# The fourth expert's first weight unit of layer two kept in dead residual and gate rows, and loaded ahead of the third expert's down weights

### What is the reference?

```python
def grouped_moe(h, router_w, router_bias, w1, w3, w2):
    ...
    out = jnp.zeros_like(h)
    for e in range(N_EXPERTS):
        he = (jax.nn.silu(h @ w1[e]) * (h @ w3[e])) @ w2[e]
        out = out + combine[:, e:e + 1] * he
    return out

for l in range(DEPTH):
    last = l == DEPTH - 1
    ...
    h2 = modulate(rmsnorm(x, g_ffn[l]), mod[:, 3, None], mod[:, 4, None])
    if last:
        tokens = h2.reshape(B * S, D)
    ...
    y = grouped_moe(tokens, router_w, router_bias, w1[l], w3[l], w2[l])
    x = x + mod[:, 5, None] * y[:B * S].reshape(B, S, D)
```

### Which lines change?

The residual rows `X` and the gate rows `gate` become two parts of one tensor, `XG`, so that the context tiles of `X` and `gate` lie side by side and make one unit of 2 MB, `spare`. In layer two alone, the fourth expert's w1 (expert 3) goes there in place of its ring slot, which stays empty for that turn; its load waits for the last normed row (`h2_done`) and no longer for a slot. The order of the loads becomes: third expert's w1, w3; fourth expert's w1; third expert's w2; fourth expert's w3, w2. The landing that each of them waits for is changed to suit. TensorE reads `spare` in that expert's up products.

```diff
--- before.py
+++ after.py
@@ -342,9 +342,10 @@
 
 
         ring = sb("ring", [P, RING, KD, CHUNK])
-        X = sb("X", [P, TILES, D])
         HT = sb("HT", [P, KD, TOK])
-        gate = sb("gate", [P, 2, D])
+        XG = sb("XG", [P, TILES + 2, D])
+        X = XG[:, 0:TILES]
+        gate = XG[:, TILES:TILES + 2]
         cst = sb("cst", [P, C_W])
         SC = sb("SC", [P, KD, 32])
         PC = sb("PC", [P, DEPTH, ROWS_N])
@@ -627,6 +628,12 @@
 
             return ring[:, x] if x < RING else extra[x - RING].rearrange("p (k n) -> p k n", k=KD)
 
+        def is_spare(l, e, turn, w):
+
+            return l == DEPTH - 1 and isinstance(turn, int) and (e, w) == (GROUPS, 0)
+
+        spare = XG[:, 2:TILES + 2].rearrange("p t d -> p (t d)").rearrange("p (k n) -> p k n", k=KD)
+
         def unit_of_ada(x):
 
             return ring[:, x].rearrange("p k n -> p (k n)").rearrange("p (k n) -> p k n", k=2)
@@ -708,40 +715,56 @@
                         src = w_in_v[l, :, :, IN_COL[name[0]] * CHUNK:(IN_COL[name[0]] + 1) * CHUNK]
                     load(l, name, src)
 
-                def load_expert(e, turn, at_e):
-
-                    for w, x in enumerate(expert_slots(l, e)):
-                        if isinstance(turn, int) and e == 1 and w == 0 and l == 0:
+                def load_expert(e, turn, at_e, which=(0, 1, 2)):
+
+                    peeled, last = isinstance(turn, int), l == DEPTH - 1
+                    for w in which:
+                        x = expert_slots(l, e)[w]
+                        if peeled and e == 1 and w == 0 and l == 0:
 
                             sp.wait_ge(h2_done[l], routed(l) // P)
-                        if isinstance(turn, int) and e == 2 and w == 0:
+                        if peeled and e == 2 and w == 0:
 
                             sp.wait_ge(x_add[l], routed(l) // P)
-                        if isinstance(turn, int) and e == 2 and w == (1 if l < DEPTH - 1 else 2):
+                        if peeled and e == 2 and w == (2 if last else 1):
 
 
                             sp.wait_ge(pl_done, l + 1)
                             sp.wait_ge(h2_out[l], 16 * (routed(l) // P))
                             sp.wait_ge(gath[l][0], 16)
                         n = expert_uses(l, e, x, turn)
-                        if not (isinstance(turn, int) and e < 2):
-
-                            y, ey = (expert_slots(l, e - 1)[w + 1], e - 1) if w < 2 else (expert_slots(l, e)[0], e)
+                        if not (peeled and e < 2):
+
+                            ey, wy = (e - 1, w + 1) if w < 2 else (e, 0)
+                            if peeled and last:
+                                ey, wy = {(2, 2): (2, 1), (3, 0): (2, 0), (3, 1): (3, 0), (3, 2): (2, 2)}.get((e, w), (ey, wy))
+                            y = expert_slots(l, ey)[wy]
                             hold(sp, ring_full[y], landed(l, ey, y, turn), sp_passed)
 
-                        if not isinstance(n, int) or n > 0:
+                        if is_spare(l, e, turn, w):
+
+                            sp.wait_ge(h2_done[l], routed(l) // P)
+                        elif not isinstance(n, int) or n > 0:
                             hold(sp, ring_free[x], n, sp_passed)
                         src = w13_v[w][l, bass.ds(at_e, 1)].squeeze(0) if w < 2 else w2_v[l, bass.ds(at_e, 1)].squeeze(0)
                         if w < 2:
-                            sp.dma_start(unit_of_slot(x), src).then_inc(ring_full[x], 16)
+                            sp.dma_start(spare if is_spare(l, e, turn, w) else unit_of_slot(x), src).then_inc(ring_full[x], 16)
                         elif pieces(x) == 1:
                             sp.dma_start(w2_of_slot(x), src).then_inc(ring_full[x], 16)
                         else:
                             for a in range(2):
                                 sp.dma_start(w2_of_slot(x)[:, a], src[:, a]).then_inc(ring_full[x], 16)
 
-                for e in range(GROUPS + 1):
+                for e in range(GROUPS - 1):
                     load_expert(e, 0, e)
+                if l == 0:
+                    load_expert(2, 0, 2)
+                    load_expert(3, 0, 3)
+                else:
+                    load_expert(2, 0, 2, (0, 1))
+                    load_expert(3, 0, 3, (0,))
+                    load_expert(2, 0, 2, (2,))
+                    load_expert(3, 0, 3, (1, 2))
                 with sp.Fori(1, (E_N - 1) // GROUPS) as i:
                     for q in range(GROUPS):
                         load_expert(1 + q, i, 3 * i + 1 + q)
@@ -1997,7 +2020,7 @@
                             last = mm(ps[SLOT * j:SLOT * (j + 1), B_W2, 0:NW], lhsT, w[:, k // 2, k % 2, j * NW:(j + 1) * NW], k == 0, k == 3)
                     last.then_inc(w2_full[l], 1)
 
-                def step(slots, prev_slot, waits, free=(), first=False):
+                def step(slots, prev_slot, waits, free=(), first=False, up=None):
                     b = pe.snap(done)
                     if not first:
                         gT_product(b, free)
@@ -2006,11 +2029,12 @@
                         for q in range(2):
                             pe.wait_ge(ring_full[slots[q]], waits[q])
                     half = NG // 2
+                    up = up or [unit_of_slot(x) for x in slots[:2]]
                     for k in range(KD):
                         lhsT = xT[:, k % NCH, k // NCH * SLOT:(k // NCH + 1) * SLOT]
                         for j in range(NG):
                             last = mm(ps[SLOT * j:SLOT * (j + 1), B_W13, 0:NW], lhsT,
-                                      unit_of_slot(slots[j // half])[:, k, j % half * NW:(j % half + 1) * NW], k == 0, k == KD - 1)
+                                      up[j // half][:, k, j % half * NW:(j % half + 1) * NW], k == 0, k == KD - 1)
                     last.then_inc(w13_full[l], 1)
                     token_columns(b + 1)
                     if not first:
@@ -2031,12 +2055,13 @@
                     else:
                         waits.append(None)
                     blocks = pe.value_load(nb[0:1, bass.ds(at_e, 1)], min_val=1, max_val=TOK // SLOT)
-                    step(sl, before[2], waits, free, first)
+                    up = [spare if is_spare(l, e, turn, w) else unit_of_slot(sl[w]) for w in range(2)]
+                    step(sl, before[2], waits, free, first, up)
                     with pe.If(blocks > 1):
 
                         hold(pe, ring_full[sl[2]], landed(l, e, sl[2], turn), pe_passed)
                         with pe.Fori(1, blocks):
-                            step(sl, sl[2], None)
+                            step(sl, sl[2], None, up=up)
 
                 token_columns(0)
                 expert(0, 0, 0, True)
```

### What does the profiler show before the change?

One profiled execution on the slowest core, in us unless ns is written; L12 is line 12 of the kernel. 1 busy time (PEld: TensorE's weight loads), 2 busy tenths in 40 slices (PEclk: granted clock), 3 DMA queues, 4 the chain that ended last, 5 costly groups with the idle time before them and its releaser, 6 DMA issues. The chain is left out here.

```text
span 1178.0 us, 23690 instructions
## 1 busy us (share of the span) xinstructions
PE 962.4 (82%) x8656; PEld 538.6 (46%) x8657; DVE 467.5 (40%) x1032; ACT 252.4 (21%) x487; POOL 219.8 (19%) x364
## 2 busy tenths in 40 slices
PE   3899999988895799999889479999896597655890
PEld 1446446455454455555445156543653354322450
DVE  1258425654565233333323367417633322211233
ACT  2100112543321122222222030123521121111120
POOL 2100000110010234334323330001000132311231
PEclk9899999999987799999989789999997698877896
DMA  9996601820005769999999794317406699999993
GB/s 368 382 361 249 265 15 72 330 91 1 1 18 225 282 263 405 422 376 420 416 420 415 302 393 183 143 71 268 171 1 226 250 408 398 409 426 424 413 377 131
DMA packets 52653, 317.83 MB, mean 270 GB/s; under 512 B 6888, under 2 KB 6968, under 8 KB 30064
## 3 DMA queue, kind: packets, MB, share of 16 engines
q1 hardware_dynamic: 40144, 284.70, 60.0%
q0 software_dynamic: 9344, 20.54, 4.9%
q10 hardware_dynamic: 3104, 11.74, 2.6%
HBM read 309.01 MB, written 12.65 MB: 273 GB/s over the span
## 5 line engine op out<-in xcount | busy, mean ns | idle before, releaser
L1693 PE MATMUL ps<-ring,area 128*32 128x256 f32 x3936 | 244.2, 399 | 43.6 <-DMA ring<-in_w 33.6
L1693 PE MATMUL ps<-ring,HT 128*128 128x512 f32 (+1 forms) x576 | 259.6, 604 | 2.3 <-ACT HT L1048 1.5
L1693 PE MATMUL ps<-area 128*32 128x256 f32 (+5 forms) x1896 | 218.3, 393 | 19.3 <-DVE area L1602 9.5
L1693 PEld LDWEIGHTS ps<-ring,area 128*32 128x32 f32 x3936 | 129.4, 115 | 130.5 <-issue 44.2
L1693 PEld LDWEIGHTS ps<-ring,HT 128*128 128x128 f32 x576 | 110.5, 197 | 129.3 <-issue 128.4
L1693 PEld LDWEIGHTS ps<-area 128*32 128x32 f32 (+2 forms) x1896 | 120.4, 137 | 43.5 <-issue 27.3
L1619 DVE COPY area<-ps 128x256 f32<-128x256 f32 x65 | 27.6, 424 | 256.3 <-PE ps L1973 250.8
L878 POOL DMA_INDIRECT expert_rows<-area x64 | 65.6, 1025 | 270.1 <-DVE area L1641 129.4
L1693 PE MATMUL ps<-HT,area 128*32 128x256 f32 x704 | 88.8, 409 | 23.0 <-DMA area<-in_w 20.3
L1099 ACT ACTIVATE area<-ps 64x256 f32<-64x256 f32 x63 | 23.8, 377 | 377.1 <-PE ps L1693 347.5
L868 POOL DMA_INDIRECT area<-h_rows,area x68 | 71.1, 1046 | 99.7 <-DVEq L1611 42.7
(11 more groups left out here) (207 smaller groups left out, 781.0 us busy)
## 6 DMA issues: line engine op xcount, KB each, us to landing
ring<-in_w SPq DMA_DIRECT2D x66, 2048.0 KB
ring<-in_w_ada SPq DMA_DIRECT2D x24, 2048.0 KB
ring<-in_w_in SPq DMA_DIRECT2D x10, 2048.0 KB
HT<-in_w SPq DMA_DIRECT2D x10, 2048.0 KB
area<-in_w SPq DMA_DIRECT2D x10, 2048.0 KB
area<-in_w SPq DMA_DIRECT2D x20, 1024.0 KB
ring<-in_w_out SPq DMA_DIRECT2D x4, 2048.0 KB
area<-expert_rows ACTq DMA_DIRECT2D x6, 1024.0 KB, 9.4
```

The costliest lines, as they stand in the source:

```text
L1693: return t_.matmul(out, lhsT, rhs, start=first, stop=last_)
```

### How fast was the old version?

| what | value |
|---|---|
| median of 3 runs | 1177.77 us (1176.55 to 1178.98) |
| the profiled execution, its span | 1179.77 us, 1178.0 us |
| TensorE busy | 962.4 us (82%) |
| VectorE, ScalarE, GpSimd busy | 467.5, 252.4, 219.8 us |
| DMA moved | 317.83 MB, mean 270 GB/s |
| moved by the queue of the weights | 284.70 MB |
| DMA queue's longest wait for a gather in layer two | 17.1 us |

### Did it help?

The edit hardly moved the run time (-0.33%).

| | before | after |
|---|---|---|
| median of 10 runs each, us | 1177.29 (1175.53 to 1179.36) | 1173.09 (1170.18 to 1174.71) |
| span of the profiled execution, us | 1178.0 | 1171.0 |
| TensorE busy, us | 962.4 | 958.2 |
| moved by the weight queue, MB | 284.70 | 284.70 |

The ratio is 0.9967, with a 95% interval of 0.9955 to 0.9979: 2.5 to 5.3 us faster. The two medians above are 4.2 us apart. The profiled execution after began its routing of layer two 2.75 us earlier than that of before (first gather at 921.33 against 924.08 us), which is no work of the change: over the eight kernels traced here that moment lies between 919.80 and 924.08 us, and at 921.10 us in one that is the kernel before but for a later release. So the traces are compared by times counted from the first gather: the end lies at 253.9 us before and at 249.7 us after, again 4.2 us apart.

A forecast was written before the change was run, and what follows sets the result against it. The prediction took the weight stream to bound layer two's expert part: 5 us won by filling the hole, about 3.5 given back, so 1177.8 - 1.2 = 1176.6 us, range 1174.2 to 1178.4.

The forecast's parts named there:

- what bounds the part, and that the hole would be filled: Layer two's expert part: weight stream bounds it; one early unit, about 5 us, fills the hole ahead of the gather.
- the next wait: Fourth expert's down weights: held until TensorE's transposes free expert 0's down slot, issued 0.8 us earlier, about 3.5 us idle.
- no harm to the gather: Gather at 924 to 927 us: strongest slower case had it delayed 2 to 3 us, giving 1179.5 us; slower by over 0.2%: 0.09.
- of 5 us won, about 3.5 go back; 1.0 to 1.5 us are left: Weight stream behind the fourth expert's second unit: new idle stretch takes back about 3.5 us; 1.0 to 1.5 us reach the end.
- the later waits of the queue are all for landings: Weight queue after the fourth expert's loads: no later wait for TensorE's releases, so the 1.0 to 1.5 us left reach the end.
- The rival that came nearest in number: Expert 0's down slot in layer two comes free early enough, all 5 us stay: 1172.8 us; no chance of its own given.

The follow-up runs named there:

- the two with the old order of loads: The changed kernel's spare rows with loads in the old order: ratio to before 0.9995; the same with experts 0 and 1's down slots released early: 0.9981.

### Why was the prediction right in its mechanism and wrong in its sum?

The prediction was 1176.6 us, in a range of 1174.2 to 1178.4, with a change of less than 0.2% either way as the likeliest outcome. The kernel took 1173.09 us, 4.2 us less than before and below the range.

**The main cause.** The 2 MB unit was moved while the DMA engines stood idle for routing and the first gather (3 GB/s in 920 to 925 us before; with the unit there, 418 GB/s in 917.25 to 921.25, which is 920 to 924 on the clock of before). When the gather began, the weight stream was 1.98 MB, or 4.8 us, ahead. The expert part is bound by that stream, so what it keeps of the lead reaches the end. About 20 us after the gather it ran dry for about 3 us, waiting until TensorE let go of the first expert's down slot, and 2.3 us of the lead were left at 52 us. Joining the tensors alone changed nothing that could be measured (ratio 0.9998). With the spare rows but the old order of loads, the stream was 3.0 us ahead at 18 us, the lead was gone 24 us after the gather, and the ratio was 0.9995.

**Right: what bounds the part, and that the hole would be filled.** It was said that the weight stream bounds the part, and that the early unit would be issued at about 914.5 us and move in 919.5 to 924.5. On the same clock it was issued at 911.96 + 2.75 = 914.71, and the lead was 4.8 us of the 5 expected.

**Right: the next wait.** It was said that the fourth expert's down weights would go out only 0.8 us earlier, held by TensorE's transposes, with about 3.5 us of idle queues behind the second unit. They went out 0.45 us earlier, the queue waited 8.4 us for TensorE, and the missing bytes of that stretch are worth 3.6 us.

**Right: no harm to the gather.** VectorE waited 3.81 us for its rows, against 3.77.

**Wrong: the step "of 5 us won, about 3.5 go back; 1.0 to 1.5 us are left".** It set the new idle stretch against a stream that was taken as whole. The stream before ran at 288 GB/s in 947 to 950 us, which is worth 0.9 us; after, no such dip follows (462 GB/s in 947 to 950, 423 in 950 to 953). What goes back is 3.6 - 0.9 = 2.7 us, and 4.8 - 2.7 = 2.1 us are left, near the 2.3 that the stream shows at 52 us. This term was 1.2 us in the sum. The measured median lies 3.5 us below the forecast: about 1 us of it is this term, 0.5 us is the starting value (1177.77 us from three runs, 1177.29 from ten), and about 2 us are more than the traces explain.

**That rest, about 2 us, stays open.** A gain of 2.3 us alone would have given 1175.0 us, inside the range. The trace of the changed kernel seems to show more, as its lead rises to 3.9 us by 94 us. But the trace of a kernel whose only edit was the joined tensors drew ahead of before by as much in that stretch. Against that trace the changed kernel leads by 2.4 us at 28 and at 52 us, by 2.5 at 94, and by 2.2 at the last weights (208.75 against 210.99 us after the gather). So the stream bears out 2.2 to 2.5 us. The interval of the measurement, 2.5 to 5.3 us, reaches down nearly to that, and against the median of 35 other runs of the kernel before, 1176.49 us, the difference is 3.4 us in place of 4.2.

The granted clock may hold part of the rest. Over those 35 runs the mean clock of TensorE lay between 0.911 and 0.921, and the time fell by about 0.8 us for each 0.001 of it. The ten runs of the changed kernel had 0.9168 in the mean, the 35 had 0.9147, which by that slope is an estimated 1.7 us. It isn't shown whether this difference is chance or comes of the change. With the first expert's down slot let go at once as well, the changed kernel had 0.9153 and was as fast (ratio 0.9971), so the clock alone doesn't settle it.

**Nearly right: "the later waits of the queue are all for landings".** It missed by 0.2 us in the changed kernel. The fifth expert's down weights waited 5.7 us for a landing and then 0.2 us for TensorE. With the first down slot let go 1.9 us earlier, the stream gained 1.7 us and gave them back 10 us later, because that wait for TensorE had grown to 2.8 us; the ratio stayed at 0.9971. With the down slots of the first two experts let go early the stream kept 4.3 us at 52 us, and the last weights went out 1.6 us earlier than in the changed kernel. So what capped the stream was TensorE's releases, one behind the other. Whether the kernel's time would fall with them, the runs could not tell: 0.998, interval 0.9957 to 1.0003.

**The rival that came nearest in number had another mechanism.** It said that the slot comes free early enough and all 5 us stay, 1172.8 us. The measured 1173.09 us is near, but the slot came free late enough to idle the queues for about 3 us, and the stream kept 2.3 us, not 5.

**A mistake in the test of it.** I took the moment of the release as given and expected that the old order with the spare rows would be as fast as the change. It was not, as TensorE came to the release 2.3 us later there, with stops of 0.63 and 3.36 us that have no wait in the profile. The weight queues had run unbroken at 438 and 415 GB/s up to 941 us, and fell to 126 GB/s in 941 to 944, within the longer stop. Moving the unit into the hole left the queues emptier during TensorE's first steps (273 GB/s in 938 to 941 us). Whether that is why TensorE was earlier isn't shown.

### What carries over to other kernels?

A hole in a bound stream is worth what the stream keeps of it: write down for each later transfer both things that it waits for, a landing and a release, with the slack of the one that isn't last, and the cap shows ahead of time. Compare the new idle stretch with the rates of the old trace in the same place, not with a full stream. Before reading a late drift of 1 to 2 us between two traces, look at the drift between two traces that differ in addresses alone.

### What did the runs show of the hardware that was not expected?

**Stops of TensorE without a shown wait are longer in two kernels.** Behind the second expert's down product TensorE stopped for 2.06 to 2.24 us in six kernels, and for 3.36 and 4.10 us in the two with the old order of loads, where the queues had run at over 400 GB/s without a gap from 931 to 940 us. In both of these the up product before it was longer too (4.9 and 4.30 us against 3.66). The Trainium skill, "Runtime: NRT & Kernel Launch", section on the mechanics of instruction fetch, says that a branch taken to a place outside the fetched pages makes the engine wait for a DMA fetch of its instructions. The stop lies where the loop over further blocks is skipped, which fits that, and the queue for instructions carried 42 packets in the profile before. No run takes the fetch apart from the rest, and a full queue can't be all of it: the kernel before had 437 GB/s at its stop of 2.06 us, and most of the stop of 3.36 us, from 940.3 to 943.66 us, fell into a stretch of 126 GB/s.

**A unit issued to empty queues starts late.** In the changed kernel the fourth expert's second unit was issued at 933.08 us, and its first bytes moved at about 934.0. Around the next issue, at 941.98, the engines ran at 86 GB/s in 941 to 944. The Trainium skill, "DMA: Bandwidth & Descriptors", section on the anatomy of one DMA, puts about 2 us of fixed cost on a transfer that GpSimd issues, part of it ahead of the first byte and most behind the last. These units are issued by SyncE, so that figure is not theirs; the trace shows about 0.9 us ahead of the first byte, and doesn't part what lies behind the last byte from the transfer.

**The last product ran at the lower clock in three of eight traces.** The last expert's up product is 64 matmuls. After waits of 1.09 to 1.59 us it took 3.66 us in three kernels; after 2.18, 2.38 and 2.79 us it took 5.30, 5.17 and 6.57 us; and after 2.52 and 2.75 us it again took 3.66 us in two others. In all eight TensorE had been busy at a granted clock of 1.00 for 4 us and more ahead of the wait, so the length of the wait alone doesn't say whether the clock falls. The windows of the changed kernel with one early release show the granted clock at 0.50, that is 1.2 GHz, through the slowest of them:

```profile
1136.00:1138.00 2.00, 1.05 (x12) 0.59 (x16) 0.00 (x0) 0.00 (x0) 1.21 (x2) 0.52 1.01 410
1138.00:1140.00 2.00, 2.00 (x28) 0.86 (x21) 0.00 (x0) 0.00 (x0) 0.00 (x0) 0.50 1.00 416
1140.00:1142.00 2.00, 2.00 (x24) 0.93 (x20) 0.00 (x0) 0.00 (x0) 0.00 (x0) 0.50 0.58 236
```

Up to 2.9 us are at stake at the very end of the chain (6.57 against 3.66 us), so this can be one source of the spread between executions.
